# RWKV-7 block: both 64-token chunks of a tile folded to 128x64 matrices per head, products as two 64x64 quarters of the array

## What was changed

The two diagonal 64x64 blocks of each matrix are kept one under the other: `sc`, `tm`, `wm` and `gt` become 128 partitions x 64 columns a head (partitions 0 to 63 chunk 0, 64 to 127 chunk 1). A product of such matrices is two matmuls of 64 rows and 64 columns: rows 0 to 63 into output partitions 0 to 63, rows 64 to 127 into output partitions 64 to 127, both in the same PSUM bank, one after the other in the program. The masks for them are folded the same way when they are loaded (three DMAs in place of one). The inverse goes in two halves of four heads (`QN, QH = 2, NH // 2`), so 10 steps; its PE products are now steps of their own in `TURN`, `g0` to `g9` (line 936) and `t0` to `t9` (line 948). The scores use four banks, two heads' steps become two (`S0`, `S1`) without `score_ready`. `X0`'s first part, `U`, `D`, `Yv` and `Yu` become 64x64 products too. The list `TURN` is written anew.

```diff
-    QN, QH = 4, NH // 4
+    QN, QH = 2, NH // 2
     NINV = QN * LEVELS
+    NSG = 4
+    CHUNK = [slice(C * c, C * c + C) for c in range(2)]
...
-        sc, gate = two("r_sc", [P, NH, 4, P]), two("r_gate", [P, W])
-        tm, wm, gt = sb("r_tm", [P, NH, P]), two("r_wm", [P, NH, P]), sb("r_gt", [P, NH, P])
+        sc, gate = two("r_sc", [P, NH, 4, C]), two("r_gate", [P, W])
+        tm, wm, gt = sb("r_tm", [P, NH, C]), two("r_wm", [P, NH, C]), sb("r_gt", [P, NH, C])
...
+        TURN = [("S0", 1), ("X0", 0), ("S1", 1), ("U0", 0), ("W2", 1), ("D0", 0), ("A1a", 2), ("ADA", 0),
+                *tri("g0"), ("A1b", 2), *tri("g1"), ("X1", 0), *tri("t0"), ("A1c", 2), *tri("t1"), ("U1", 0),
...
-                            sp.dma_start(masks[:, :], dr["masks"]).then_inc(masks_loaded, 16)
+                            for c in range(2):
+                                paired = dr["masks"][CHUNK[c], 0:N_PAIRED * P].rearrange("p (n m) -> p n m", m=P)
+                                sp.dma_start(masks[CHUNK[c], 0:N_PAIRED * C].rearrange("p (n m) -> p n m", m=C),
+                                             paired[:, :, CHUNK[c]]).then_inc(masks_loaded, 16)
...
+                            for n in range(2):
+                                for q, c in ((0, 0), (1, 1), (0, 1), (1, 0)):
+                                    d = CHUNK[q]
+                                    at = (4 * a + 2 * n) * C
+                                    mm = pe.matmul(bk[4 + 2 * s + q][CHUNK[c], at:at + x * C],
+                                                   f[("bt", "zt")[n]][d, j, CHUNK[c]], kr[p][d, j, 0:x, CHUNK[c]],
+                                                   start=True, stop=True)
...
+                        for m in range(QH):
+                            h = n % QN * QH + m
+                            for c in CHUNK:
+                                mm = pe.matmul(bk[4 + n % QN][c, m * C:(m + 1) * C], sc[p][c, h, 0, :], tm[c, h, :],
+                                               start=True, stop=True)
+                        mm.then_inc(gt_done.sem, 1)
...
+                            for c in CHUNK:
+                                pair = (wm[p][c, h, :], gt[c, h, :])
+                                last = n // QN == LEVELS - 1
+                                mm = pe.matmul(bk[6 + n % QN][c, m * C:(m + 1) * C], pair[last], pair[not last],
+                                               start=True, stop=True)
...
-                            pe.matmul(bk[1][:, cols], bz_t[p][rows, 1, cols], v_t[p][rows, cols], start=True, stop=False)
-                            mm = pe.matmul(bk[1][:, cols], bz_t[p][rows, 0, cols], u[rows, cols], start=False,
-                                           stop=True)
+                            for n, from_ in ((1, v_t[p]), (0, u)):
+                                for q in range(2):
+                                    cols = slice((2 * j + q) * HD, (2 * j + q + 1) * HD)
+                                    mm = pe.matmul(bk[1][CHUNK[q], j * HD:(j + 1) * HD], bz_t[p][rows, n, cols],
+                                                   from_[rows, cols], start=(n == 1), stop=(n == 0))
```

More of the change, by code:

```diff
@@ L94, in mask_views, with folded_mask_views @@
         at += n * m
+    return views
+PAIRED = {"smask": 4, "tmask": LEVELS + 1, "wmask": LEVELS + 1}
+N_PAIRED = sum(PAIRED.values())
+PLAIN = {n: MASKS[n][1] for n in MASKS if n not in PAIRED}
+FOLD_COLS = N_PAIRED * C + sum(PLAIN.values())
+def folded_mask_views(masks):
+    views, at = {}, 0
+    for what, n in PAIRED.items():
+        views[what] = masks[:, at:at + n * C].rearrange("p (n m) -> p n m", n=n)
+        at += n * C
+    for what, m in PLAIN.items():
+        views[what] = masks[:, at:at + m]
+        at += m
     return views
@@ L594, in block_rwkv @@
         sig = lambda n, per_turn=1, step=1: Signal(sem(n), per_turn, step)
-        masks = sb("r_masks", [P, MASK_COLS])
-        per = {**per, **mask_views(masks)}
+        masks = sb("r_masks", [P, FOLD_COLS])
+        per = {**per, **folded_mask_views(masks)}
+        identc = sb("r_identc", [P, C])
         wud, wua = sb("wud", [LORA, W]), sb("wua", [P, W])
@@ L809, in _ @@
                 pe.wait_ge(init_done, 1)
-                def grow(i, p, n):
-                    if n < QN:
-                        pe.wait_ge(w2_ready.sem, w2_ready.this(i, 1))
-                    else:
-                        pe.wait_ge(tw_upd.sem, tw_upd.this(i, n + 1 - QN))
-                    for m in range(QH):
-                        h = n % QN * QH + m
-                        mm = pe.matmul(bk[4 + n % 2][:, m * P:(m + 1) * P], sc[p][:, h, 0, :],
-                                       tm[:, h, :], start=True, stop=True)
-                    mm.then_inc(gt_done.sem, 1)
                 def front(step, i, p):
@@ L931, in front @@
                         mm.then_inc(tgt_done.sem, 1)
-                        if n + 2 < NINV:
-                            grow(i, p, n + 2)
                 def back(step, i, p):
@@ L1002, in _ @@
                 act.activation(ha0[:, :], vc[:, V_A0:V_A0 + WT], ACT.Copy, scale=0.5)
+                for c in CHUNK:
+                    act.copy(identc[c, :], ident[c, c]).then_inc(identc_ready, 1)
                 act.wait_ge(init_done, 1)
@@ L1168, in front @@
                             dve.wait_ge(x_done.sem, x_done.last(i, 1))
-                        for h in (2 * int(step[1]), 2 * int(step[1]) + 1):
-                            dve.wait_ge(score_done.sem, score_done.this(i, h + 1))
-                            c = 2 if i >= OT0 else 1
-                            used = lambda a: a.rearrange("p (n x) t -> p n x t", x=2)[:, :, 0:c, :]
-                            tt(used(sc[p][:, h, :, :]), used(bk[6 + h % 2][:, :].rearrange("p (n t) -> p n t", n=4)),
-                               used(per["smask"][:, :, :]), ALU.mult).then_inc(score_ready.sem, 1)
+                        s = int(step[1])
+                        every = slice(0, 4) if i >= OT0 else slice(0, 4, 2)
+                        mask = per["smask"][:, every, :]
+                        for q in range(2):
+                            dve.wait_ge(score_done.sem, score_done.this(i, 2 * s + q + 1))
+                            heads = slice(4 * s + q, 4 * s + q + 3, 2)
+                            raw = bk[4 + 2 * s + q][:, :].rearrange("p (a n t) -> p a n t", a=2, n=4)
+                            tt(sc[p][:, heads, every, :], raw[:, :, every, :],
+                               mask.unsqueeze(1).to_broadcast([P, 2, 4 if i >= OT0 else 2, C]), ALU.mult)
                     elif step == "W2":
```

113 lines of the change are left out of this document (52 added, 61 removed).

## The computation

```python
def step(S, inp):                      # one token, per head: S is 64 x 64
    r_t, w_t, k_t, v_t, kk_t, a_t = inp
    sa = einsum('bhvk,bhk->bhv', S, -kk_t)
    S = S * w_t + sa[..., None] * (kk_t * a_t) + v_t[..., None] * k_t
    return S, einsum('bhvk,bhk->bhv', S, r_t)
_, y = lax.scan(step, S0, (r, w, k, v, kk, a))      # T = 2048 tokens
```

## Baseline

| | us |
|---|---|
| median of 3 runs (slowest core) | 1774.25 |
| fastest, slowest run | 1771.54, 1790.29 |
| span of the profiled execution, slowest core (core 2) | 1769.7 |
| spans of the 8 cores | 1751.6 to 1769.7 |
| PE busy | 1521.1 (86%) |
| PE weight loads busy | 1378.3 (78%) |
| DVE busy | 958.1 (54%) |
| ACT busy | 625.2 (35%) |
| POOL busy | 442.0 (25%) |

### Profiler output for the unedited kernel

One profiled execution on the slowest core, in us unless ns is written; L12 is line 12 of the kernel. 1 busy time (PEld: TensorE's weight loads), 2 busy tenths in 40 slices (PEclk: granted clock), 3 DMA queues, 4 the chain that ended last, 5 costly groups with the idle time before them and its releaser, 6 DMA issues. The chain is left out here.

```text
span 1769.7 us, 28520 instructions; the slowest of 8 cores (1751.6 to 1769.7 us)
## 1 busy us (share of the span) xinstructions
PE 1521.1 (86%) x10766; PEld 1378.3 (78%) x10766; DVE 958.1 (54%) x1716; ACT 625.2 (35%) x1522; POOL 442.0 (25%) x414
## 2 busy tenths in 40 slices
PE   3689999688898988988888887489999579789997
PEld 3589999678888888888887777467788367679996
DVE  4543331056666666666666665344332468656554
ACT  0455552233333333333332321121111258534442
POOL 4416210123333333333333443011111104100000
PEclk9789999679989899899999998689999889889999
DMA  6665542201111111111111220266654699536551
GB/s 215 165 206 178 186 163 78 85 14 38 39 38 38 39 38 38 38 38 38 39 38 46 70 72 1 70 184 195 184 154 121 144 240 198 156 97 207 188 185 63
DMA packets 168318, 191.30 MB, mean 108 GB/s; under 512 B 9084, under 2 KB 147414, under 8 KB 166390
## 3 DMA queue, kind: packets, MB, share of 16 engines
q1 hardware_dynamic: 168038, 187.90, 37.3%
q0 software_dynamic: 144, 1.57, 0.3%
HBM read 141.97 MB, written 47.48 MB: 107 GB/s over the span
## 5 line engine op out<-in xcount | busy, mean ns | idle before, releaser
L1081 ACT COPY r_gt<-r_b 128x256 f32<-128x256 f32 x320 | 119.2, 373 | 328.9 <-PE r_b L820 328.6
L820 PE MATMUL r_b<-r_tm,r_sc 128*128 128x128 f32 x1280 | 210.5, 293 | 23.2 <-DVE r_tm L1183 23.0
L820 PEld LDWEIGHTS r_b<-r_tm,r_sc 128*128 128x128 f32 x1280 | 183.2, 208 | 26.5 <-DVE r_tm L1183 26.1
L929 PE MATMUL r_b<-r_gt,r_wm 128*128 128x128 f32 x1024 | 172.3, 293 | 26.4 <-DVE r_wm L1196 22.0
L417 PE MATMUL p_m<-p_uth,p_whi 128*128 128x256 f32 (+1 forms) x624 | 181.0, 290 | 15.8 <-DVE p_utl L520 15.8
L417 PE MATMUL p_m<-p_utl,p_whi 128*128 128x256 f32 (+1 forms) x624 | 180.8, 290 | 0.0
L417 PE MATMUL p_m<-p_uth,p_wlo 128*128 128x256 f32 (+1 forms) x624 | 179.4, 287 | 0.0
L929 PEld LDWEIGHTS r_b<-r_gt,r_wm 128*128 128x128 f32 x1024 | 140.4, 199 | 40.6 <-issue 29.0
L417 PEld LDWEIGHTS p_m<-p_uth,p_whi 128*128 128x128 f32 (+1 forms) x624 | 121.2, 194 | 16.3 <-DVE p_utl L520 16.1
L1196 DVE STREAM_TRANSPOSE r_wm<-r_tm 128x256 f32<-128x256 f32 x256 | 114.1, 446 | 19.7 <-issue 0.4
L1192 DVE COPY_PREDICATED r_tm<-r_masks,r_b 128x128 f32<-128x128 int32 x256 | 83.5, 326 | 73.4 <-PE r_b L929 68.9
(11 more groups left out here) (337 smaller groups left out, 3648.4 us busy)
## 6 DMA issues: line engine op xcount, KB each, us to landing
m_raw<-in_w_mlp SPq DMA_DIRECT2D x32, 1024.0 KB, 6.3
r_adas<-in_w_ada SPq DMA_DIRECT2D x16, 1024.0 KB
scratch_prw<-p_stage SPq DMA_DIRECT2D x77, 128.0 KB, 2.7
p_xs<-in_x SPq DMA_DIRECT2D x8, 1024.0 KB, 7.5
scratch_uh<-p_uth SPq DMA_DIRECT2D x8, 1024.0 KB, 9.8
scratch_ul<-p_utl SPq DMA_DIRECT2D x8, 1024.0 KB, 12.1
f_raw<-in_w_in SPq DMA_DIRECT2D x16, 512.0 KB, 9.1
f_uth<-scratch_uh SPq DMA_DIRECT2D x16, 512.0 KB, 7.2
```

Source lines behind the costliest of these rows:

```text
L820: mm = pe.matmul(bk[4 + n % 2][:, m * P:(m + 1) * P], sc[p][:, h, 0, :], tm[:, h, :], start=True, stop=True)
L929: mm = pe.matmul(tw[:, m * P:(m + 1) * P], pair[lv == LEVELS - 1], pair[lv < LEVELS - 1], start=True, stop=True)
L1081: act.copy(gt[:, hs, :], bk[4 + m % 2][:, 0:QH * P].rearrange("p (h n) -> p h n", h=QH)).then_inc(gt_ready.sem, 1)
```

## Expected

PE's queue plus gaps was taken to bound each turn. Plain turns 96 us, output turns 20, first and last inverse turns 16, last turn 2: 134 off the 1769.7 span, 1640 as median; range 1600 to 1715, its own 1600 to 1675.

## On the chip

Run time went down by 4.9%.

| | before | after |
|---|---|---|
| median | 1774.96 us, 4 runs (1771.54 to 1790.29) | 1692.36 us, 4 runs (1688.26 to 1699.1) |
| ratio | 1 | 0.951 [0.945, 0.958] |
| span of the profiled execution | 1769.7 us | 1693.5 us |

The change is worth 83 us by the medians, and 4.9% by the ratio; the forecast was 134 us and 1640. The time lies inside the range of 1600 to 1715, outside the forecast's own range of 1600 to 1675, and next to the first rival, "the gaps grow" at 1700. In some executions the cores of one die or of both show a lower granted clock and take some per cent longer; the medians, ranges and ratios of the experiments leave those out.

The account below looks back on a forecast made before the run.

Parts of the forecast that it names:

- the gaps grow: Rival: two halves cover PE's waits less and the clock falls more often, turns of 41 not 37, 1700 us; chance 0.14.
- a queue of 27.8 us: PE's work per turn after the change, 7.8 us less than before, 10 of it the inverse.
- gaps of 9.0: PE's waits per turn summed by walking the new list, the longest 2.4 us at the first transpose.
- The quarters run side by side: Inverse on PE: both quarters of a head overlap, 320 records at 0.031, about 10 us a turn, 7.9 saved.
- the serial rival: Rival: quarters run one after the other, inverse 18.6 us, 1 us less a turn, 1759 us in all; chance 0.12.
- a drain at each change: Rival: changing quarter drains the array, 0.15 us each, 24 us a turn, about 2130 us; chance 0.05.
- `D` at 1.9 us and scores at 2.0: PE prices: `D` 32 records at 0.058, 0.1 to 0.2 lost a turn; scores 64 records at 0.031.
- the open end: `D` on PE: if column halves overlap too, 1.8 us a turn gained; with a few gaps closed, 1600 us.
- The copy is under `D0`: The large predicated copy on DVE, half as large now, leaves PE's gap and lies under `D0`.
- 0.3 at `X1` for the state: PE's gap ahead of `X1`, waiting for the state, taken as 0.3 us a turn.
- the gaps stay as they are: PE's gaps per turn: 9.0 us after against 8.4 before, unchanged within a microsecond.
- The fourth rival: Rival: quarter products leave PE at the low clock for whole turns, 57 us a turn, 1955 us; chance 0.03.

Follow-up runs that it names:

- E3: Changed kernel with each head's first quarter computed twice in the inverse instead of both quarters, copies scaled by 0.001; 1989.59 us, ratio 1.118 to the kernel before.
- e9: Changed kernel with the state update `D` put back to 128 columns, two products in place of four; 1723.72 us.
- E1: Changed kernel with one wait added, so POOL's conditioning product starts after the first half of the state is written; 1663.3 us, ratio 0.934 to the kernel before.
- e7: Kernel before the change with one wait added, so POOL's conditioning product starts after the first half of the state; 1732.2 us, ratio 0.971.
- e2: Changed kernel with unread matmuls on PE, 8 of 64 weight columns ahead of `X1` and 6 of 128x128 ahead of the transposes; 1642.04 us, ratio 0.923.
- e12: Changed kernel with POOL waiting for the first half of the state and unread matmuls ahead of `U0`, `D0`, `X1`, the transposes and `g4`; 1608.11 us.
- e11: Changed kernel with only `TURN` reordered: the inverse's last products stand ahead of the transposes, no work added; 1623.83 us.
- e5: Changed kernel with unread single 64x64 quarter products on PE, 15 ahead of `X1` and 12 ahead of the transposes; 1684.0 us, ratio 0.944.

## Review

### Why the prediction was right or wrong

The forecast had the sign and, in its first part, the mechanism; it was 52 us too low. For a plain turn it said a queue of 27.8 us and gaps of 9.0, 36.8 in all. Measured are 33.6 busy and 8.0 idle, 41.6.

- **The quarters run side by side: right.** 0.032 us a record against the 0.031 taken. Both quarters write one bank. The Trainium skill, TensorEngine Tiling (Array Packing), section Restrictions and Gotchas, holds that different row tiles cannot access one PSUM bank at a time, which would be the serial rival; here, with the two on different partitions, the 16 records take 0.52 us, so the measurement decides against it. E3 shows what one quarter at a time costs. The rivals of serial quarters and of a drain at each change fell.
- **`D` at 1.9 us and scores at 2.0: mis-sized, both too dear.** `D` takes 0.9 where 1.9 was taken, twice a turn, since column halves on one row half overlap as well, and the scores, with all four quarters, take 1.0 for the 64 records. That is 2.0 + 1.0 = 3.0 us a turn in the change's favour. The prediction had named it for `D` as the open end and took the other; e9 puts it at about 31 us.
- **"The copy is under `D0`", with 0.3 at `X1` for the state: wrong.** The copy did escape from POOL's product, but the product moved onto the state scaling, and `X1` waited 3.42 us where it met it. The step that failed asked which DVE instruction would be rid of POOL and not which would meet it next. E1: 29 us. This is not why the gain fell short, though: the same contention cost the kernel before 53 us (e7), and the forecast had counted only some 0.2 us a turn for what the smaller copy gives back. So in the difference between the kernels the contention worked for the change, by luck.
- **The gaps: right in the sum, partly by luck, and wrong in comparison.** 9.0 forecast, 8.0 measured. But the state took 1.7 a turn where 0.3 was forecast, and the others were smaller than the walk had them: 2.1 for 2.4 at the transposes, 0.8 for 1.1 at `U0`, 0.6 for 0.9 at `D0`, 0.5 for 0.7 at `S0`. And "the gaps stay as they are" compared them with 8.4 before, which was 44 us minus a queue priced by records; measured as idle time, as 8.0 is, the plain turn of before had 4.6, and even its full-clock turn 44 - 38.65 = 5.35. The priced queue lacked the fill of each step, and that was booked as gap. Idle time rose by 3.4, and by 3.3 between the two kernels rid of the contention.
- **The clock taken as before: wrong, and the largest term.** With the cheaper products the queue at full clock is about 27.8 - 3.0 = 24.8 by the forecast's own prices; busy time was 33.6. The difference of 8.8 us holds the fill of the steps (which is about 38.65 - 35.6 = 3.0 in the full-clock turn of before) and the clock: 0.76 in place of 0.93. So the clock costs some 6 us a turn against full speed, 90 in all as an estimate. Between the two kernels without the contention busy time fell by 6.3 us a turn, where 7.8 + 3.0 = 10.8 were due, and that leaves 4.5 for the clock. Two numbers bear it out from outside: e2 gained 50 us, the larger part by the clock, with work added, and e12 gained 55 over e1 in the same way. The price of a low clock was mis-sized as well: rows 9 gave 1.62 us for 1.15, but the granted clock there was 0.65, and at the lower level the same work takes twice the time. The fourth rival named this mechanism at 1955 and gave it 0.03; it came in parts of a turn and not in whole ones (a mean of 0.76 between the levels 0.5 and 1 is the lower one for 48% of the time, 14% before), and so ended near the first rival, whose text ("the clock falls more often") describes it best.

What was missed in method: the clock was held against PE's busy share alone, and the longest gap, 2.4 at the transposes, was counted once. It is paid twice: 2.02 us of waiting, then some 1.6 us more for the products and transposes behind it at the lower clock, with the changes of shape between them (e11). And e3 had hardly a gap and the lowest clock of all, so a walk of gaps alone could not have given the clock.

**What stays open.** What exactly moves the clock. E3 (0.53 at 95% busy, one quarter at a time), the change (0.76 at 81%, pairs), e5 (0.86) and e2 (0.90, both at 84%) and e12 (0.95 at 91%) do not order themselves by busy time, and no run varied one property of the matmuls with the gaps and the contention held equal. Nor was it shown how e1's and e11's gains add.

### What to carry to other kernels

Small products on different quarters of the array do run together, also within one bank on different partitions, so block-diagonal work is worth splitting. But count what the clock gives back: look at the granted clock of the stretch after the change, and at the order behind the longest wait of PE, for what stood behind the waits of 2.02 and 3.42 us here ran at the lower clock; put ready products ahead of waiting ones. And when an instruction leaves a collision with POOL by becoming shorter, ask which instruction now stands in its place: one wait that pins POOL's work behind it was worth 29 us here and 53 in the kernel before.

### What the runs showed of the hardware that was not expected

- All four quarters of the array take float32 64x64 products together: 32 records in 0.49 us, 0.015 each, against 0.032 in pairs and 0.058 alone at full clock. Column halves on the same rows overlap too: 32 records of `D` in 0.9 us, against 2.0 for the same work as 16 records of 128 columns (e9).
- PE 95% busy had a granted clock of 0.53 (e3), the lowest of all; at 0.53 a lone quarter's record took 0.115 us.
- The state scaling, with both operands in SBUF, took 5.10 us for 0.85 beside a POOL product and its sums, and its neighbour with one operand in PSUM kept its 0.85.
- Matmuls that nobody needs made the changed kernel 50 us faster and the kernel before 0.9% slower.
